# Norm steps, gates, splits and casts of a ConvFFN trunk put at other items

### What does this kernel compute?

```python
xp = layer_norm(ALPHA * xp + hp, ln_g[i, 0], ln_b[i, 0])     # hp: the mixer's output projection
gu = x @ w_up                                # conv_ffn
g, u = gu[..., :D_FF], gu[..., D_FF:]
gc = conv_b + sum(conv_w[j] * gfull[:, j:j + T] for j in range(CONV_W))
h = (silu(gc) * u) @ w_down
xp = layer_norm(ALPHA * xp + h, ln_g[i, 1], ln_b[i, 1])
```

### Which lines change?

- The mean of the first chunk's norm comes one item earlier and that of the second one item later; the third chunk's norm starts nine items into the up projection in place of seven.
- The turned x is made one part to an item in place of two, and its halves are split in the order in which the products use them.
- The gate (SiLU output times up projection) of a unit is run one item later, and its store is issued one item later.
- A "c" unit's weight block is split in one operation of 1024 columns in place of two of 512.
- ScalarE casts down blocks before it casts hidden rows of the same item.

```diff
+def whole(n, operand):
+    return UNITS[n][0] == "c" and operand in (A11, A21)
 def operand_plan():
...
-            free = last[place(n, operand)] + 1
+            if UNITS[n][0] == "c" and operand in (A12, A22):
+                last[place(n, operand)] = end
+                continue
+            free = max(last[place(n, operand) + k] for k in range(2 if whole(n, operand) else 1)) + 1
...
     if stage == 0:
-        return stage_end(0) + 2 + at + (1 if what in ("mean", "var") else 0)
+        return stage_end(0) + 2 + at + (1 if what == "var" else 0)
     if stage == 1 and what == "mean":
-        return stage_end(1) + 2
+        return stage_end(1) + 3
...
-        return (O_ITEMS, O_ITEMS + 7)[stage - 1] + at + late
+        return (O_ITEMS, O_ITEMS + 9)[stage - 1] + at + late
...
-TURNED_X = norm_block(NCH - 1, "low", 12)
+TURNED_X = norm_block(NCH - 1, "low", 12) + 1
+TURN_LOW_AT = {T2: 3, T3: 4, T1: 5, T4: 6}
...
-                    todo.append((AT["g", n, m, 0] + 3.5, lambda m=m: store_first(m)))
+                    todo.append((AT["g", n, m, 0] + 4.5, lambda m=m: store_first(m)))
...
-                src = raw_of(n, operand)
-                act.copy(operand_hi(n, operand), src).then_inc(s_whi, 1)
+                src = raw_of(n, operand, size)
+                act.copy(operand_hi(n, operand, size), src).then_inc(s_whi, 1)
...
-                for c1, kt in HIDDEN_AT.get(b, ()):
-                    hidden_high(c1, kt)
                 for e in DOWN_AT.get(b, ()):
                     if DOWN[0] + e < n_items:
                         split_down(e)
+                for c1, kt in HIDDEN_AT.get(b, ()):
+                    hidden_high(c1, kt)
...
-                for k in (1, 2):
-                    if b == TURNED_X + k:
-                        turned_high(TURN_ORDER[2 * k - 2])
-                        turned_high(TURN_ORDER[2 * k - 1])
+                for i, at in TURN_LOW_AT.items():
+                    if b == TURNED_X + at - 1:
+                        turned_high(i)
...
-                if done(b - 1, "u"):
-                    gate(b, done(b - 1, "u")[1])
+                if done(b - 2, "u"):
+                    gate(b - 1, done(b - 2, "u")[1])
...
-                for k in (0, 1):
-                    if b == TURNED_X + k:
-                        turn_x(TURN_ORDER[2 * k])
-                        turn_x(TURN_ORDER[2 * k + 1])
-                for k in range(4):
-                    if b == TURNED_X + 2 + k // 2:
-                        turned_low(TURN_ORDER[k])
+                if 0 <= b - TURNED_X < 4:
+                    turn_x(TURN_ORDER[b - TURNED_X])
+                for i, at in TURN_LOW_AT.items():
+                    if b == TURNED_X + at:
+                        turned_low(i)
...
-                    if kt % 4 == 0:
+                    if kt % 4 == 0 and (n, operand) in LOW:
                         pe.wait_ge(s_wlo, lows((n, operand)))
```

More of the change, by code:

```diff
@@ L1433, in trunk, with operand_hi, operand_lo @@
         flat_o = [x[:, :, :].rearrange("p m c -> p (m c)") for x in o_first]
-        def operand_hi(n, operand):
+        def operand_hi(n, operand, size=1):
             i = place(n, operand)
-            return w_hi[:, i // 2, HB * (i % 2):HB * (i % 2 + 1)] if i < 6 else flat_o[0][:, HB * (i - 6):HB * (i - 5)]
-        def operand_lo(n, operand):
+            return w_hi[:, i // 2, HB * (i % 2):HB * (i % 2 + size)] if i < 6 else flat_o[0][:, HB * (i - 6):HB * (i - 5)]
+        def operand_lo(n, operand, size=1):
             i = place(n, operand)
-            return w_lo[:, i // 2, HB * (i % 2):HB * (i % 2 + 1)] if i < 6 else flat_o[1][:, HB * (i - 6):HB * (i - 5)]
+            return w_lo[:, i // 2, HB * (i % 2):HB * (i % 2 + size)] if i < 6 else flat_o[1][:, HB * (i - 6):HB * (i - 5)]
         over = [overlay[:, i * KT * CW:(i + 1) * KT * CW] for i in range(2)]
@@ L1446, in trunk, with raw_of @@
         raw_up = [raw[:, i] for i in range(RING)] + [over[1][:, 3 * HB:5 * HB]]
-        def raw_of(n, operand):
+        def raw_of(n, operand, size=1):
             block = raw_up[(2 * n + (1 if operand in (A21, A22) else 0)) % 4]
-            return block[:, HB:2 * HB] if operand in (A12, A22) else block[:, 0:HB]
+            return block[:, HB:2 * HB] if operand in (A12, A22) else block[:, 0:HB * size]
         def hidden(x, kt, n):
@@ L1748, in split_operand @@
             def split_operand(n, operand, free):
+                size = 2 if whole(n, operand) else 1
                 act.wait_ge(s_blk, free)
@@ L2022, in split_operand @@
                 dve.wait_ge(s_whi, lows((n, operand)))
-                src = sum_at[operand] if operand in sum_at else raw_of(n, operand)
-                dve.tensor_tensor(operand_lo(n, operand), src, f32(operand_hi(n, operand)), ALU.subtract).then_inc(s_wlo, 1)
+                size = 2 if whole(n, operand) else 1
+                src = sum_at[operand] if operand in sum_at else raw_of(n, operand, size)
+                dve.tensor_tensor(operand_lo(n, operand, size), src, f32(operand_hi(n, operand, size)), ALU.subtract).then_inc(s_wlo, 1)
             def split_down(e):
@@ L2070, in turned_low @@
             def turned_low(i):
-                dve.wait_ge(s_thi, TURN_ORDER.index(i) + 1)
+                dve.wait_ge(s_thi, list(TURN_LOW_AT).index(i) + 1)
                 hi, lo = (turned(x, i).rearrange("p (k c) -> p k c", k=KT // 2) for x in range(2))
@@ L2397, in pair_product @@
                 if r == 0 and what < B11:
-                    pe.wait_ge(s_tlo, TURN_ORDER.index(what) + 1)
+                    pe.wait_ge(s_tlo, list(TURN_LOW_AT).index(what) + 1)
                 if r == 0 and i == 0:
```

### What did one profiled run look like?

How to read it: one execution, slowest core, us unless ns; L and a number is a source line. 1 busy time by engine, 2 the same in 40 slices (tenths; PEclk the granted TensorE clock), 3 DMA queues, 4 the chain that set the end, 5 groups by cost and what they waited for, 6 DMA issues and landing times. The chain is left out here.

```text
span 3066.9 us, 55192 instructions
## 1 busy us (share of the span) xinstructions
PE 2971.0 (97%) x20587; PEld 2851.4 (93%) x20587; DVE 1937.1 (63%) x4128; ACT 1514.2 (49%) x3355; POOL 800.7 (26%) x813
## 2 busy tenths in 40 slices
PE   8999999999999989989999999999899899999998
PEld 7999999999999969989999999989799899999997
DVE  3234343343434367888888767679778788887666
ACT  4555554555554543563444444457746544344453
POOL 4444443444344413310000012244332100000112
PEclk9999999999999999999999999999999999999999
DMA  6766776678577464432222565411144322225563
GB/s 227 291 240 231 268 275 240 242 265 292 192 253 273 161 214 167 143 128 81 95 83 93 170 189 181 140 51 52 56 160 132 125 90 95 85 93 170 189 209 115
DMA packets 143849, 518.00 MB, mean 169 GB/s; under 512 B 25392, under 2 KB 69824, under 8 KB 140752
## 3 DMA queue, kind: packets, MB, share of 16 engines
q1 hardware_dynamic: 143072, 513.70, 48.7%
q0 software_dynamic: 224, 0.26, 0.1%
q10 hardware_dynamic: 288, 0.52, 0.0%
HBM read 452.94 MB, written 238.66 MB: 226 GB/s over the span
## 5 line engine op out<-in xcount | busy, mean ns | idle before, releaser
L102 PE MATMUL a_gemm<-x_hi,a_w_hi 128*128 128x352 f32 (+1 forms) x1728 | 560.7, 325 | 11.7 <-DVE x_lo L718 11.7
L103 PE MATMUL a_gemm<-x_lo,a_w_hi 128*128 128x352 f32 (+1 forms) x1728 | 553.6, 320 | 0.0
L104 PE MATMUL a_gemm<-x_hi,a_w_lo 128*128 128x352 f32 (+1 forms) x1728 | 551.4, 319 | 0.0
L102 PE MATMUL bank<-t_t_hi,w_hi 128*128 128x340 f32 (+1 forms) x1376 | 441.4, 321 | 6.7 <-DVE w_lo L2031 6.7
L103 PE MATMUL bank<-t_t_lo,w_hi 128*128 128x340 f32 (+1 forms) x1376 | 438.1, 318 | 0.0
L104 PE MATMUL bank<-t_t_hi,w_lo 128*128 128x340 f32 (+1 forms) x1376 | 437.5, 318 | 0.0
L102 PE MATMUL bank<-x_hi,w_hi 128*128 128x352 f32 (+1 forms) x1152 | 377.9, 328 | 28.9 <-DVE w_lo L2024 26.6
L103 PE MATMUL bank<-x_lo,w_hi 128*128 128x352 f32 (+1 forms) x1152 | 372.7, 324 | 0.0
L104 PE MATMUL bank<-x_hi,w_lo 128*128 128x352 f32 (+1 forms) x1152 | 371.8, 323 | 0.0
L102 PEld LDWEIGHTS a_gemm<-x_hi,a_w_hi 128*128 128x128 f32 x1728 | 325.7, 188 | 13.9 <-issue 9.7
L810 DVE CUSTOM_DVE_ANT_0 a_sp<-a_scores,a_mask 128x128 f32<-128x128 f32 (+1 forms) x384 | 112.1, 348 | 354.7 <-PE a_scores L993 354.6
(11 more groups left out here) (341 smaller groups left out, 6571.6 us busy)
## 6 DMA issues: line engine op xcount, KB each, us to landing
roll<-cache SPq DMA_DIRECT2D x128, 1023.5 KB
raw<-w_down_k SPq DMA_DIRECT2D x110, 512.0 KB, 4.3
raw<-w_up SPq DMA_DIRECT2D x106, 512.0 KB, 3.6
raw<-w_a SPq DMA_DIRECT2D x72, 512.0 KB, 3.8
roll<-cache SPq DMA_DIRECT2D x16, 2044.0 KB
raw<-w_o SPq DMA_DIRECT2D x48, 512.0 KB, 3.5
t_overlay<-w_up SPq DMA_DIRECT2D x34, 512.0 KB, 4.5
h_scr<-rows SPq DMA_DIRECT2D x44, 340.0 KB, 4.6
```

Of the source, the lines that this page charges most:

```text
L102: pe.matmul(out, w_hi, x_hi, start=first, stop=False)
L103: pe.matmul(out, w_hi, x_lo, start=False, stop=False)
L104: return pe.matmul(out, w_lo, x_hi, start=False, stop=last)
```

### How fast was the old version?

| what | before |
|---|---|
| time, median of 3 runs | 3066.54 us |
| profiled execution: its own time | 3068.83 us |
| profiled execution: span | 3066.9 us |
| TensorE matmul busy | 2971.0 us (97%) |
| VectorE busy | 1937.1 us (63%) |
| ScalarE busy | 1514.2 us (49%) |
| GpSimd busy | 800.7 us (26%) |

### Did it help?

New time over old: 1.0088, so slower.

The changed kernel took 3096.33 us (median of 4 runs, 3091.07 to 3103.41) against 3069.56 us for the kernel before in the same comparison: a ratio of 1.0088, 95% interval 1.0062 to 1.0115. It is slower by some 27 us. The profiled execution of the changed kernel is the longest of its four (3103.41 us, span 3101.6 us).

The account below looks back on a forecast made before the run. TensorE was taken to bound the kernel, busy 2971.0 of 3066.9 us. The terms summed as 3066.5 - 18 - 4 - 3 + 6 = 3047.5, so about 3048 us, range 3031 to 3066.

Parts of the forecast that it names:

- TensorE bounds, and only its waits can move: Whole kernel: TensorE is busy 2971.0 of 3066.9 us with unchanged matmuls; only its waits in the two ConvFFN trunks can move.
- Two thirds of the waits for operand blocks go, 18 us, and 4 us for sums and output projection: ConvFFN trunks: of 26.6 us waiting for operand low halves about 18 go; token sums and output projection together lose about 4.
- The later gate costs only a bank wait of 3 us per trunk: First single-chunk unit: reuses an up bank whose gate now follows the new unit's convolution; new TensorE wait, some 3 us per trunk.
- The size of the bank wait, 6 us in both trunks: Same bank wait: 2.4 us from eviction start to convolution end, plus a 0.52 us gate; 6 us in all.
- The prediction's way to slower: Waits only move to other items, turned x comes late, bank waits add as much again for the turn: 3079 us; slower 0.08.
- Casting down blocks ahead of hidden rows gains 3 us: ScalarE's cast order: casting down blocks before hidden rows takes 3 us off TensorE's 6.7 us of waits for down blocks.

### Why was the prediction wrong?

The forecast was 3048 us, some 19 us faster; the changed kernel took 3096.33 us, some 27 us slower. The main cause is one number in the list of SyncE: the store of a unit's hidden row was issued one item later, behind the loads of later weight blocks. With that one number put back and everything else left as changed, the kernel took 3065.11 us against 3096.33 us, 31 us less (35 us by their ratios to the kernel before, 0.9974 and 1.0088). Three ratios to the kernel before split the change: norms, turn and whole-block splits alone 0.9938; with the down casts ahead of the hidden rows 0.998; with the gate and its store later as well 1.0088. In parts of the time of before (about 3070 us) that is -19 us, +13 us and +33 us, together +27 us, each known to several us.

Point by point, as the prediction had it:

- *TensorE bounds, and only its waits can move.* Nearly right. In the profiled executions the same 20587 matmuls were busy 2971.0 us before, 2980.3 us in the changed kernel and 2970.3 us with the store's place put back, so part of the profiled difference is longer matmuls, not waits. From 1240 to 1400 us the granted clock was 0.96 in the changed kernel and 0.98 in the other two. But the changed kernel's profiled execution is the longest of its four, 7 us above their median, and with only the cast order put back, which leaves the waits for operands and gate nearly as long (28.9 and 16.7 us), the matmuls were busy 2969.4 us. How many of the 10 us come with the late store stays open.
- *Two thirds of the waits for operand blocks go, 18 us, and 4 us for sums and output projection.* Right, as long as the store stays early. With the store's place put back and the gate left late the waits for operand blocks fell from 26.6 to 10.7 us, 16 us of the 18 forecast; with the gate early as well they fell only to 15.5 us, so the later gate does its part. The waits for the token sums and the output projection fell from 10.7 to 5.0 us, 5.7 us where 4 were forecast. With gate, store and cast order all as before, the kernel gained 0.62%, 19 us. That this is so near the 22 us forecast is in part luck: the operand waits fell by 10 us there, and all of TensorE's waits named here, with 2.8 us of new ones for the gate, by some 12 us.
- *The later gate costs only a bank wait of 3 us per trunk.* This is the step that failed: the later store was put at nothing, without a reason. The prediction followed the gate to the matmul that reuses its bank and not to the store that empties its buffer. The hidden row has two buffers, so the tap of unit m + 2 (ScalarE's step that writes a new hidden row) waits until the store of unit m has landed. The diff moved that store from 3.5 to 4.5 items after its unit's start, and the weight loads of a later unit are listed at 4.0. These loads wait for low halves that VectorE has yet to make; SyncE stands at that wait while the finished row lies ready. ScalarE then waits at the tap, 64.2 us in 20 waits (none in the kernel before, 2.8 us with the store put back), with the casts of the next blocks behind it, and so VectorE's low halves, and with them the next loads, come later still. A third buffer with the gate and the store left late removes the waits and gives 3065.38 us, the same as the store put back. Moving gate and store alone in the kernel before gives 3097.03 us. The later gate without the later store costs nothing that can be seen: with the store put back, the kernel took 0.9974 of the time of before with the gate late and 0.998 with the gate early.
- *The size of the bank wait, 6 us in both trunks.* (The bank is that of the thirteenth unit; the prediction says the twelfth.) With gate and store alone moved it was 6.5 us; in the whole change it was 18.2 us, and with the store put back still 13.1 us. The prediction's way to slower, with as much again for the turn, had put it at 12 us. The turn of x falls in the same items, and ScalarE stands at a turn's cast ahead of the eviction that this gate needs. No run shows the turn's place by itself. ScalarE in the changed kernel, while TensorE waits for the gate from 1377.80 to 1386.91 us (the cast of the turn, then the eviction; start us, duration us, operation, idle time before it and what ended it):

```profile
1378.56 1.32 ACT L1831 CAST t_t_hi<-rows 128x1360 fp32r<-128x1360 f32 x1 [5.21 <-DVE rows L2079]
...
1382.97 0.44 ACT L1796 COPY t_small<-bank 128x352 f32<-128x352 f32 x1
```

- *Casting down blocks ahead of hidden rows gains 3 us.* Wrong in sign: with only the cast order put back the changed kernel went from 3096.33 to 3085.87 us, and TensorE's waits for down blocks from 14.3 to 7.2 us. The prediction looked at the priority of the cast and not at what it waits for. The timeline of ScalarE in the changed kernel:

```profile
1762.53 1.05 ACT L1776 CAST w_hi<-raw 128x1024 fp32r<-128x1024 f32 x1 [2.21 <-DMA raw<-w_down_k]
1763.48 0.87 ACT L1837 CAST o_hi<-t_small 128x352 fp32r<-128x352 f32 x2
1767.04 1.05 ACT L1776 CAST w_hi<-raw 128x1024 fp32r<-128x1024 f32 x1 [2.69 <-DMA raw<-w_down_k]
1767.99 0.87 ACT L1837 CAST o_hi<-t_small 128x352 fp32r<-128x352 f32 x2
```

and SyncE's queue beside it:

```profile
1764.55 0.80 SPq L1693 DMA_DIRECT2D t_small<-h_scr  x2
1765.38 0.43 SPq L1673 DMA_DIRECT2D raw<-w_down_k  x1
```

  The cast stands before a block that has not landed. The casts of hidden rows behind it then start at once, with no wait of their own: their rows had come and were held up. Their buffers come free late, so the loads of the next hidden rows, and the down load behind them in the queue, are issued late: SyncE's waits for hidden-row buffers rose from 102.6 us to 134.4 us and are 106.7 us with the order put back.

Both errors are one oversight: the forecast walked the lists of TensorE, VectorE and ScalarE but not that of SyncE, where a wait of one transfer holds up every transfer listed after it. The traces show it as the queue's own waits: in the kernel before, the stores stood 162.3 us in 34 waits at the head of the queue for their gates, so that each left at once; in the changed kernel that was 48.5 us in 6, because the rows were mostly ready and the queue was held by loads. With a third buffer it was 37.9 us in 6 and cost nothing: a store that leaves late costs where its buffer is wanted.

SyncE's waits for a gate, before and after:

```profile
SPq L1668 <- DVE t_small L2126: 162.3, 34, 13.8
```

```profile
SPq L1678 <- DVE t_small L2137: 48.5, 6, 9.5
```

The Trainium skill, on its page "DMA: Bandwidth & Descriptors" (section "Anatomy of one DMA — SWDGE (gpsimd) path", which otherwise describes transfers that GpSimd issues), says that DMA engines do not wait on semaphores and that any such wait happens on the issuing sequencer before dispatch. These traces agree, for transfers that SyncE issues: in the changed kernel one store left at 1321.03 us, 3.1 us after its gate had ended at 1317.94 and 0.37 us after a load that had waited on SyncE for a low half ending at 1320.63.

Not tried: the gate one item later with the cast order put back and the store early; and which of norm move, turn and whole-block split makes the 19 us, and which of them the longer bank wait.

### What carries over to other kernels?

When a step moves to a later item, follow its output through the issuing queue as well: where its transfer stands among others that wait, how many buffers it has, and who writes the next one. A store should stand ahead of loads that wait for work which itself stands behind that store's buffer. And a cast that is put first for its urgency is first only if its input has landed; otherwise it holds up work that was ready.

### What did the runs show of the hardware?

A stall of TensorE cost more than its own length. In the changed kernel, after TensorE had stood for 9.11 us before a gate, the matmuls ran at a granted clock of 0.50 (the lower level, 1.2 GHz) and came 0.29 us apart, until some 4.6 us later the full 2.4 GHz were granted again and they came 0.16 us apart: some 15 matmuls at 0.13 us more, an estimate of 2 us for this stall. The kernel with the store's place put back shows the same after its wait of 7.34 us, for some 3.7 us. TensorE's timeline in the changed kernel:

```profile
1386.91 0.66 PE L102 MATMUL bank<-x_hi,w_hi 128*128 128x352 f32 x1 [9.11 <-DVE t_small L2137]
1387.37 0.49 PE L103 MATMUL bank<-x_lo,w_hi 128*128 128x352 f32 x1
1387.66 0.49 PE L104 MATMUL bank<-x_hi,w_lo 128*128 128x352 f32 x1
...
1391.69 0.32 PE L103 MATMUL bank<-x_lo,w_hi 128*128 128x352 f32 x1
1391.86 0.32 PE L104 MATMUL bank<-x_hi,w_lo 128*128 128x352 f32 x1
```

What such stretches add up to over the whole kernel is not shown. The traces of the changed kernel and of the one with the store's place put back differ by 36.3 us of span: 20.8 us of waits for operand blocks, 5.1 us of waits for the gate, and 10.0 us in which the same matmuls ran longer. That the stalls make these 10.0 us is not shown: the changed kernel's profiled execution was the longest of its four, and with only the cast order put back, and the waits for operand blocks and gate nearly as long, the matmuls were busy 2969.4 us.
